# The root of the second norm by square root and reciprocal instead of logarithm and exponential

**Profile.** The page is one execution under the profiler, slowest core; times in us unless marked ns, Lnnn a source line. Parts: engine busy times, 40 slices in busy tenths (PEclk is TensorE's granted clock), DMA queues, the critical chain, the costliest instruction groups (busy, mean ns, idle before and its releaser), DMA issues.

```text
span 2431.7 us, 35168 instructions
## 1 busy us (share of the span) xinstructions
PE 2360.8 (97%) x13644; PEld 2190.8 (90%) x13644; DVE 1183.3 (49%) x2129; ACT 697.0 (29%) x951; POOL 1166.8 (48%) x592
## 2 busy tenths in 40 slices
PE   5899999999999999999999999998999999999999
PEld 3889999999987799955579999998999999999999
DVE  3369999999997323236532662117222212212213
ACT  4352112444433436557531110014010010010101
POOL 2411223788885422213325675666455455454453
PEclk9999999999999999999999999999999999999999
DMA  9112333222245322271025664420111111111012
GB/s 322 38 51 76 116 120 113 89 89 89 90 154 162 110 71 81 85 231 35 14 74 176 216 221 133 163 61 5 50 39 52 39 43 52 35 47 56 26 48 96
DMA packets 243551, 229.06 MB, mean 94 GB/s; under 512 B 12056, under 2 KB 214402, under 8 KB 243195
## 3 DMA queue, kind: packets, MB, share of 16 engines
q1 hardware_dynamic: 198528, 135.48, 18.7%
q10 hardware_dynamic: 44923, 92.29, 11.1%
HBM read 174.44 MB, written 53.30 MB: 94 GB/s over the span
## 4 chain that ended last, share of the span: by engine, by line
PE 90%; ACT 3%; DVE 2%; DMA 2%; issue 2%; POOL 2%; ACTq 0%; DVEq 0%; POOLq 0%
PE acc L2141 69%; PE acc L2330 7%; PE acc L2440 2%; PE acc L2467 2%; PE acc L2153 1%; PE aux L2454 1%; PE acc L2268 1%; PE aux L2165 1%; DMA st<-in_w_dw_dram 1%; DVE score L1600 1%; PE acc L2529 0%; PE acc L2280 0%; ACT acc L900 0%; PE aux L2245 0%; PE acc L2408 0%
## 5 line engine op out<-in xcount | busy, mean ns | idle before, releaser
L2141 PE MATMUL acc<-xa,whi 128*128 128x364 f32 (+1 forms) x3312 | 821.5, 329 | 0.8 <-DVE st L1800 0.8
L2141 PEld LDWEIGHTS acc<-xa,whi 128*128 128x128 f32 x3312 | 585.4, 188 | 8.3 <-issue 7.1
L2141 PE MATMUL acc<-xa,wlo 128*128 128x364 f32 (+1 forms) x1656 | 543.7, 328 | 0.0
L2141 PE MATMUL acc<-xb,whi 128*128 128x364 f32 (+1 forms) x2064 | 509.6, 328 | 1.6 <-POOL wlo L691 0.9
L688 POOL TENSOR_TENSOR whi<-raw,one 128x512 fp32r<-128x512 f32 (+2 forms) x129 | 199.0, 1542 | 386.1 <-PE acc L2141 360.1
L2141 PEld LDWEIGHTS acc<-xb,whi 128*128 128x128 f32 x2064 | 364.8, 188 | 2.2 <-issue 1.1
L2141 PE MATMUL acc<-xf,whi 128*128 128x364 f32 (+1 forms) x1464 | 362.7, 329 | 0.0
L724 POOL TENSOR_TENSOR wlo<-raw,whi 128x1024 fp32r<-128x1024 f32 x70 | 180.3, 2576 | 336.0 <-ACT whi L953 303.1
L2141 PE MATMUL acc<-xb,wlo 128*128 128x364 f32 (+1 forms) x1032 | 338.4, 328 | 0.0
L2141 PEld LDWEIGHTS acc<-xa,wlo 128*128 128x128 f32 x1656 | 311.6, 188 | 0.0
L1682 DVE SCALAR_TENSOR_TENSOR aux<-apad,wdwT,aux 128x373 f32<-128x373 f32 (+1 forms) x540 | 278.0, 604 | 0.0
(11 more groups left out here) (360 smaller groups left out, 2928.6 us busy)
## 6 DMA issues: line engine op xcount, KB each, us to landing
raw<-in_w_in_dram SPq DMA_DIRECT2D x88, 512.0 KB, 3.8
wmod<-in_w_ada_dram SPq DMA_DIRECT2D x32, 512.0 KB, 4.2
raw<-in_w_dram SPq DMA_DIRECT2D x32, 512.0 KB, 3.8
raw<-in_w_dram SPq DMA_DIRECT2D x64, 256.0 KB, 2.7
gate_d<-st ACTq DMA_DIRECT2D x24, 546.0 KB, 2.9
st<-gate_d ACTq DMA_DIRECT2D x24, 546.0 KB, 5.2
m_d<-st ACTq DMA_DIRECT2D x16, 546.0 KB, 3.5
st<-m_d ACTq DMA_DIRECT2D x16, 546.0 KB, 5.5
```

Source lines behind the costliest of these rows:

```text
L2141: last = nc.tensor.matmul(acc[0:m, s, c, 0:width(c)], w[:, s, k, 0:m], x[:, half, k, CW * c:CW * c + width(c)], start=(k == 0 and p == 0), ...
```

**Old kernel.**

| what | value |
|---|---|
| median of 3 runs | 2434.23 us (2432.47 to 2435.72) |
| profiled execution: own time, span | 2433.46 us, 2431.7 us |
| TensorE busy, share of the span | 2360.8 us, 97% |
| VectorE, ScalarE, GpSimd busy | 1183.3, 697.0, 1166.8 us |
| mean granted TensorE clock | 0.994 of full speed |
| matmuls of the first two MLP tiles (L2520) | 1642.7 to 1676.6 us |
| chain of waits inside the second norm, on VectorE with short pieces of issue time | 1654.98 to 1674.56 us |

**Computes.**

```python
def rms_norm(x, g):
    xf = x.astype(jnp.float32)
    y = xf * lax.rsqrt(jnp.mean(xf * xf, axis=-1, keepdims=True) + EPS)
    return (y * g).astype(x.dtype)
...
    x = x + g1 * (m @ W['w_o'])

    h2 = rms_norm(x, W['g_norm2']) * (1 + sc2) + sh2
    f = jnp.square(jax.nn.relu(h2 @ W['w_1'] + W['b_1'])) @ W['w_2'] + W['b_2']
    x = x + g2 * f
```

**Modification.** ScalarE makes one activation per third, a square root of mean plus epsilon, instead of a logarithm and an exponential with scale -0.5. The activation that fetches the table ahead of time is a square root too. VectorE inverts the square root in place, in a pass of its own, before the three passes of the refinement, which stay as they are.

```diff
             act.wait_ge(br_lo, 2 * KT)
-            nc.scalar.activation(st[:, 3, 0:1], eps[:, 0:1], ACT.Ln).then_inc(rt_ln, 1)
+            nc.scalar.activation(st[:, 3, 0:1], eps[:, 0:1], ACT.Sqrt).then_inc(rt_ln, 1)
...
-            def log_of_mean(c):
+            act.wait_ge(rt_ln, 3)
+
+            def root_of_mean(c):
                 act.wait_ge(sq_mm, c + 2)
-                nc.scalar.activation(st[:, 2, span(c)], norm_bank(c), ACT.Ln, bias=eps[:, 0:1]).then_inc(rt_ln, 1)
-
-            def root_of_mean(c):
-                act.wait_ge(rt_ln, c + 4)
-                nc.scalar.activation(st[:, 3, span(c)], st[:, 2, span(c)], ACT.Exp, scale=-0.5).then_inc(rt_ok, 1)
+                nc.scalar.activation(st[:, 3, span(c)], norm_bank(c), ACT.Sqrt, bias=eps[:, 0:1]).then_inc(rt_ok, 1)
...
             last_squares(0)
-            log_of_mean(0)
             root_of_mean(0)
             last_squares(1)
             for c in range(CH):
@@ -1422,8 +1419,6 @@
                     if c == 0 and k == 2:
                         last_squares(2)
                     if c == 0 and k == 4:
-                        log_of_mean(1)
-                        log_of_mean(2)
                         root_of_mean(1)
                         root_of_mean(2)
                     rounded_row(c, k)
@@ -1983,6 +1978,7 @@
             def refined_root(c):
                 dve.wait_ge(rt_ok, c + 2)
                 y, t = st[:, 3, span(c)], norm_bank(c)
+                step(nc.vector.reciprocal(y, y))
                 step(nc.vector.scalar_tensor_tensor(t, t, EPS, y, ALU.add, ALU.mult))
```

**Effect.** The kernel needs nearly the same time, 0.21% more.

The changed kernel took 2439.56 us (median of 15 runs, 2435.46 to 2443.81) against 2434.23 us before (15 runs, 2430.23 to 2438.49). The ratio is 1.0021 with a 95% interval of 1.0013 to 1.0029, which is 3.2 to 7.1 us: slower, by about 5.3 us. The profiled execution was a short one: 2435.46 us, with a span of 2433.7 us.

A forecast was written before the change was run, and what follows sets the result against it. The prediction took VectorE's chain through the second norm, for which TensorE waits, as the bound: 9.3 us for three reciprocals less 3.7 us gone is +5.6 us, so 2439.8 us, range 2435.6 to 2444.5 us.

The forecast's parts named there:

- The path: Second norm: TensorE waits for it and is busy almost to the end afterwards, so a microsecond there is one at the end.
- What falls away: ScalarE's roots in the second norm: 1.8 us in the first third, together with VectorE's later waits at most 3.7 us.
- The reciprocal: Three reciprocals of 128x364 on VectorE's chain: 3.1 us each between bounds of 0.55 and 5.6 us, together 9.3 us.
- the estimate of eight cycles an element: Reciprocals on VectorE, from the skill's repeat count at 0.96 GHz: 3.0 us each, and a sum of +5.4 us.
- rows would be faster: Rows of the second norm while GpSimd rests: may give back as much as the clock's microsecond.
- a microsecond for the clock: TensorE: longer gaps may drop its granted clock for a while and add a microsecond.
- the sum of 5.6 us: Whole kernel: 9.3 us of added reciprocals less 3.7 us gone, slower; slower had a chance of 0.60.

**Why the prediction was right, and which of its terms was off.**

**The main cause.** VectorE carries the chain through the second norm, and the change puts three reciprocals of 128x364 on it, 2.42 us each. These 7.3 us cost more than the 3.7 us of waiting that ScalarE's shorter root saves. With the reciprocals the kernel took 5.3 us more than before (2439.56 against 2434.23 us); without them, and all else of the change kept, it took 2431.52 us beside 2433.54 us of before. With half of their columns it took 2435.08 us. The traces say it more sharply. From the first third's root on ScalarE to TensorE's first matmul behind the MLP's first two tiles, which is called the norm here, it took 42.69 us before, 46.94 us after the change and 39.58 us with the change less its reciprocals: 7.36 us between the last two, which is three times the 2.45 us from one reciprocal's start to the next instruction.

**The path was read rightly.** The prediction held that no microsecond of the norm hides, since TensorE waits for it and is busy afterwards. In six traces, of the two kernels and of variants of them, the time behind the norm was 753.96 to 754.03 us, however long the norm had taken.

**What falls away was sized rightly.** The prediction let go at most 3.7 us of waiting on VectorE: 1.8 us for the table load and exponential of the first third, 0.25 us for ScalarE and 1.63 us for GpSimd later. VectorE's waits in the norm fell from 6.3 + 1.8 + 1.6 = 9.7 us to 4.2 + 1.8 = 6.0 us, which is 3.7 us. Of the two table loads and two exponentials that ScalarE lost in the other thirds, only the 1.9 us that VectorE had waited for came back.

**The reciprocal was oversized.** Between bounds of 0.55 and 5.6 us the prediction took 3.1 us, from half of the 14 ns by which a one-element reciprocal exceeds a plain one-element pass. Measured were 2.42 us: 6.24 ns for each column and 0.14 us fixed. On the chain, with the step to the next instruction, three took 7.35 us and not 9.3 us. The trap is in the one-element row: of the 159 ns that it took, about 150 are fixed by this fit, so a row of one element says next to nothing of the price of 364. The Trainium skill (VectorE: DVE Perf Modes, section "Walkthrough: the 8-slice pipeline in each mode") gives the divide a repeat count of 8; the estimate of eight cycles an element at the page's 0.96 GHz, 3.0 us a pass, came out too high as well. Here the measured 2.42 us decides.

**Two smaller terms made up the difference.** The first is that rows on VectorE grew by about half a microsecond: its busy time rose by 7.81 us, of which 7.26 us are reciprocals. The prediction had held it possible that rows would be faster; they were slower. Once ScalarE's roots are short, GpSimd works while VectorE does the last row of the first third, and the two passes that apply gain and shift there took 0.66 and 1.11 us where they had taken 0.47 us each. With the reciprocals left out and GpSimd still at work there, they took 0.65 and 1.12 us; with the reciprocals added to the kernel before, where GpSimd rests there, 0.47 and 0.46 us. So the norm grew by 4.25 us in one trace. The second is TensorE's granted clock. The reciprocal delays the second third's residual, and TensorE stands idle 2.18 us instead of 1.54 us in the middle of the output projection's last tile. In one trace of the changed kernel the work behind that gap ran at a granted clock of 1.00, in another at 0.61, between its two levels of 1.2 and 2.4 GHz; there it took 3.80 us instead of 2.50 us, and the norm was 1.56 us longer in all. The prediction had named a microsecond for the clock without adding it to the sum. How often an execution pays it, and whether the kernel before ever does behind its 1.54 us, stays open, because that one was traced only once. Later in the norm the clock fell as well, to a mean over the whole norm of 0.96 before and 0.93 in the changed kernel's first trace. This cost nothing there, since VectorE carried the chain: with the reciprocals left out the mean was 1.00, and the norm was shorter by no more than the three reciprocals. The measured 5.3 us (3.2 to 7.1 us) holds both traces, 4.25 and 5.81 us.

**So the sum of 5.6 us met the measured 5.3 us partly by luck:** 2 us too much for the reciprocals (9.3 against 7.35 us) stood against half a microsecond of slower rows and a clock term of up to 1.6 us that the sum left out.

**What to carry to other kernels.**

Moving work from one engine to another pays only by which of them carries the chain: here ScalarE lost 5.3 us of busy time, of which 3.7 us came back, and the engine that the end waits for took on 7.8 us. Before an operation such as a reciprocal goes on such an engine, measure it at the size in question; a row of another length set only wide bounds here, 0.55 to 5.6 us. And compare the changed stretch between two events of the trace, not whole spans, where single executions scattered by more than the change (6.5 us ahead of the norm against 5.3 us).

**What the runs showed of the hardware.**

- A reciprocal of 128 partitions of f32 on VectorE took 2415 ns at 364 columns, 1280 ns at 182 and 159 ns at one: 6.24 ns a column over 0.14 us. A plain pass over 364 columns took 0.55 us.
- TensorE's granted clock behind one and the same idle gap differed between executions. The same matmuls ran at 1.00 after gaps of 1.04, 1.54 and 2.18 us, at a mean of 0.61 after another gap of 2.18 us, and at 0.60 after one of 3.99 us. Each of the five gaps was seen in one trace.
- Ahead of the norm, the length of an execution went with the granted clock: 1632.80 us with about 17 us at the lower level, 1639.29 and 1639.32 us with about 34 us.
- A pass of VectorE that applies gain and shift to 128x364 took 0.46 to 0.47 us with GpSimd at rest and 0.53 to 1.19 us with GpSimd at work through most of it.
